# One block for the load and all stages of both layers, with waits on single transfers and producers

**Profile.** One profiled execution on the slowest core, in us unless ns is written; L12 is line 12 of the kernel. 1 busy time (PEld: TensorE's weight loads), 2 busy tenths in 40 slices (PEclk: granted clock), 3 DMA queues, 4 the chain that ended last, 5 costly groups with the idle time before them and its releaser, 6 DMA issues. The chain is left out here.

```text
span 2040.1 us, 34471 instructions
## 1 busy us (share of the span) xinstructions
PE 1961.3 (96%) x14152; PEld 1707.8 (84%) x14152; DVE 1430.2 (70%) x1858; ACT 1088.0 (53%) x1637; POOL 336.3 (16%) x187
## 2 busy tenths in 40 slices
PE   6999998999999999999979999998999989999999
PEld 5888887899788788889869988887998988888887
DVE  5785765675676567666756666765676758999997
ACT  5444672554544444446545554444455447777775
POOL 1660005000264026400140004610000000000000
PEclk9999999999999999999999999998999989999999
DMA  9655430343665366534205446654333318999994
GB/s 359 257 225 186 145 124 24 126 166 124 227 246 208 137 255 245 194 137 166 83 11 202 164 157 251 231 185 112 124 124 120 139 62 325 369 365 378 371 370 192
DMA packets 56246, 402.46 MB, mean 197 GB/s; under 512 B 6360, under 2 KB 6544, under 8 KB 7840
## 3 DMA queue, kind: packets, MB, share of 16 engines
q1 hardware_dynamic: 51504, 370.74, 48.4%
q0 software_dynamic: 4592, 29.58, 4.3%
HBM read 399.23 MB, written 1.06 MB: 196 GB/s over the span
## 5 line engine op out<-in xcount | busy, mean ns | idle before, releaser
L279 DVE TENSOR_TENSOR weights_split<-ring,weights_split 128x1024 fp32r<-128x1024 f32 x696 | 928.6, 1377 | 174.8 <-ACT weights_split L269 174.4
L269 ACT CAST weights_split<-ring 128x1024 fp32r<-128x1024 f32 x696 | 694.5, 1050 | 234.6 <-PE ps L296 217.1
L294 PE MATMUL ps<-weights_split,act_hi 128*128 128x512 f32 (+1 forms) x960 | 358.6, 374 | 22.2 <-DVE weights_split L279 17.2
L295 PE MATMUL ps<-weights_split,act_hi 128*128 128x512 f32 (+1 forms) x960 | 351.8, 366 | 0.0
L296 PE MATMUL ps<-weights_split,act_lo 128*128 128x512 f32 (+1 forms) x960 | 351.8, 366 | 0.0
L294 PE MATMUL ps<-act_hi,weights_split 128*128 128x256 f32 x992 | 291.8, 294 | 9.8 <-PEq L327 4.6
L296 PE MATMUL ps<-act_hi,weights_split 128*128 128x256 f32 x992 | 284.1, 286 | 0.0
L295 PE MATMUL ps<-act_lo,weights_split 128*128 128x256 f32 x992 | 284.1, 286 | 0.0
L294 PEld LDWEIGHTS ps<-weights_split,act_hi 128*128 128x128 f32 x960 | 182.3, 190 | 54.3 <-DVE weights_split L279 17.2
L296 PEld LDWEIGHTS ps<-weights_split,act_lo 128*128 128x128 f32 x960 | 182.0, 190 | 32.4
L295 PEld LDWEIGHTS ps<-weights_split,act_hi 128*128 128x128 f32 x960 | 182.5, 190 | 29.8
(11 more groups left out here) (532 smaller groups left out, 3043.6 us busy)
## 6 DMA issues: line engine op xcount, KB each, us to landing
ring<-stream SPq DMA_DIRECT2D x348, 1024.0 KB, 4.9
stretch<-ada_in POOLq DMA_DIRECT2D x24, 1024.0 KB, 5.5
act_lo_room<-mem_in SPq DMA_DIRECT2D x2, 1024.0 KB, 6.1
consts<-w_consts SPq DMA_DIRECT2D x1, 1376.0 KB, 7.7
x<-x_in SPq DMA_DIRECT2D x1, 1024.0 KB, 4.9
stretch<-mem_in POOLq DMA_DIRECT2D x1, 1024.0 KB, 9.8
bias_t<-bias_scratch POOLq DMA_DIRECT2D x1, 1024.0 KB, 7.2
out<-x SPq DMA_DIRECT2D x4, 256.0 KB, 2.1
```

What stands on the lines that cost most here:

```text
L269: core.nc.scalar.copy(self.hi[:, self.place(i), part], core.slot(chunk)[:, part]).then_inc(self.rounded.sem, 1)
L279: core.nc.vector.tensor_tensor(self.lo[:, self.place(i), part], core.slot(chunk)[:, part], self.hi[:, self.place(i), part].bitcast(F32), A ...
L294: nc.tensor.matmul(out, lhs[0], rhs[0], start=start, stop=False, **kw)
L295: nc.tensor.matmul(out, lhs[0], rhs[1], start=False, stop=False, **kw)
```

**Timings so far.**

| what | value |
|---|---|
| time, median of 3 runs | 2042.1 us |
| span of the profiled execution | 2040.1 us |
| PE busy | 1961.3 us (96%) |
| DVE busy | 1430.2 us (70%) |
| ACT busy | 1088.0 us (53%) |
| DMA traffic in the first fortieth of the span | 359 GB/s |
| DMA traffic, mean | 197 GB/s |

**Task.**

```python
def first_block(x, mem, ...):
    for l in range(DEPTH):                                  # DEPTH = 2
        x = x + 0.5 * swiglu_ffn(rms_norm(x, ffn1_norm_g[l]), ffn1_w_in[l], ffn1_w_out[l])
        proj = rms_norm(x, mix_norm_g[l]) @ w_mix_in[l]
        y_rwkv = rwkv7_time_mix(proj[..., :RWKV_PROJ], ...)
        y_moba = moba_attention(q_m, k_m, v_m, rel_bias)    # the other columns of proj
        x = x + jnp.concatenate([y_rwkv, y_moba], axis=-1) @ w_mix_out[l]
        x = x + memory_cross_attention(rms_norm(x, xattn_norm_g[l]), rms_norm(mem, mem_norm_g[l]), ...)
        x = x + 0.5 * swiglu_ffn(rms_norm(x, ffn2_norm_g[l]), ffn2_w_in[l], ffn2_w_out[l])
    return rms_norm(x, final_norm_g)
```

**Change tried.**

`load_stage` and the ten stages of the two layers share one block, so that the meetings between them are gone. What they had ordered is now ordered by single waits: on each first transfer (x, params, consts, the tables), on the blocks of x as the stage before finishes them (`made_by`, `await_made`), and on named signals of the stage before. The first transfers go in another order: x, params, chunks 0 and 1, consts, chunk 2, the tables, chunks 3 and 4. GpSimd's transfers of a feed-forward stage wait for a used chunk; the first products of `mix_in_stage` go over the blocks of x in the order in which they are finished.

```diff
--- before.py
+++ after.py
...
@@ -221,19 +222,25 @@
             self.fill(sp, c + RING)
 
 
-def load_stage(core, first):
-
-
-    nc = core.nc
-    loaded = core.sig("first_inputs_loaded", 16 * len(first), of_dma=True)
-    with nc.Block(no_gpsimd_drain=True) as block:
-        @block.sync
-        def _(sp):
-            for dst, src in first:
-                sp.dma_start(dst, src).then_inc(loaded.sem, 16)
-            for c in range(RING):
-                core.fill(sp, c)
-            sp.wait_ge(loaded.sem, loaded.at(16 * len(first)))
+def load_stage(core, x, params, consts, table):
+
+    core.x_loaded = core.sig("x_loaded", 16, of_dma=True)
+    core.params_loaded = core.sig("params_loaded", 16, of_dma=True)
+    core.consts_loaded = core.sig("consts_loaded", 16, of_dma=True)
+    core.table_loaded = core.sig("table_inputs_loaded", 16 * len(table), of_dma=True)
+
+    @core.block.sync
+    def _(sp):
+        sp.dma_start(*x).then_inc(core.x_loaded.sem, 16)
+        sp.dma_start(*params).then_inc(core.params_loaded.sem, 16)
+        for c in range(2):
+            core.fill(sp, c)
+        sp.dma_start(*consts).then_inc(core.consts_loaded.sem, 16)
+        core.fill(sp, 2)
+        for dst, src in table:
+            sp.dma_start(dst, src).then_inc(core.table_loaded.sem, 16)
+        for c in range(3, RING):
+            core.fill(sp, c)
 
 
 class Splitter:
@@ -338,7 +345,7 @@
             prod = stretch[:, 5120:5632].rearrange("p (t n) -> p t n", t=TT)
         hid_hi = core.sb("mlp_hidden_hi", [P, 2, 2, S], F32R, ctx=ctx)
         hid_lo = core.sb("mlp_hidden_lo", [P, 2, 2, S], F32R, ctx=ctx)
-        block = ctx.enter_context(nc.Block(no_gpsimd_drain=True))
+        block = core.block
         turned = ps[:, 7, :].rearrange("p (f t) -> p f t", f=2)
 
         @block.sync
@@ -416,7 +423,10 @@
 
             gate_up(0, 0)
             gate_up(0, 1)
+            if start == 0:
+                pe.wait_ge(core.consts_loaded.sem, core.consts_loaded.at(16))
             if table:
+                pe.wait_ge(core.table_loaded.sem, core.table_loaded.at(core.table_loaded.n))
                 table.tensor_row(pe, 7)
             acts.total(pe, 7)
             for j in range(steps - 2):
@@ -448,6 +458,7 @@
         if part or loads:
             @block.gpsimd
             def _(pool):
+                pool.wait_ge(core.used, max(start, 1))
                 for dst, source in loads:
                     nc.gpsimd.dma_start(dst, source).then_inc(core.rest.sem, 16)
                 if table:
@@ -471,6 +482,9 @@
                     act.wait_ge(core.used, used_by(chunks(j - 2)[2]))
                 nc.scalar.copy(hid_hi[:, j % 2, :, :], turned).then_inc(hidden_rounded.sem, 1)
 
+            if start == 0:
+                act.wait_ge(core.x_loaded.sem, core.x_loaded.at(16))
+                act.wait_ge(core.params_loaded.sem, core.params_loaded.at(16))
             acts.round(act, range(acts.begun, 4))
             if split < 1:
                 weights.round(act, 0)
@@ -508,9 +522,9 @@
                 part.scalar(act, part_bank)
             if table:
                 table.scalar_root(act, part_bank)
-            for i in range(ahead.begun if ahead else 0):
-                act.wait_ge(x_final.sem, x_final.at(i + 1))
-                ahead.round(act, [i])
+            if ahead:
+                ahead.made_by(x_final)
+                ahead.round(act, range(ahead.begun))
 
         @block.vector
         def _(dve):
...
@@ -590,8 +605,19 @@
         self.rooted = core.sig(f"act_mean_square_rooted_{turn}", 1)
         self.inverted = core.sig(f"act_root_inverted_{turn}", 1)
 
+    def made_by(self, final):
+
+        self.made = final.sem, final.base
+
+    def await_made(self, eng, blocks):
+        sem, base = self.made
+        eng.wait_ge(sem, base + blocks)
+
     def round(self, act, places):
-        for k in [self.order[i] for i in places]:
+        for i in places:
+            k = self.order[i]
+            if self.made:
+                self.await_made(act, i + 1)
             self.core.nc.scalar.activation(self.hi[:, k, :], self.src[:, k, :], ACT.Copy,
                                            scale=self.gain[:, k:k + 1]).then_inc(self.rounded.sem, 1)
 
...
@@ -799,7 +826,9 @@
 
             def product_chunk(c):
                 weights.await_split(pe, c)
-                if c >= 4:
+                if c < 4:
+                    acts.await_made(pe, c + 5)
+                else:
                     sig, k = chunk_taken(c - 4 if c < 6 else c - 2)
                     pe.wait_ge(sig.sem, sig.at(k))
                 w = weights.parts(c, "p (k n) -> p k n", k=KB)
@@ -807,14 +836,15 @@
                 for m in range(2):
                     if m and 0 <= c - FIRST_TICK - 2 < MAPS:
                         do_transposes(c - FIRST_TICK - 2)
-                    for k in range(KB):
+                    order = BLOCK_ORDER if c == 0 else range(KB)
+                    for k in order:
                         if c == 0 and m == 0:
                             acts.await_block(pe, k)
                         if c in v_part:
                             lhs, mov = [t[:, k, m * P:(m + 1) * P] for t in (hi, lo)], [t[:, k, :] for t in w]
                         else:
                             lhs, mov = [t[:, k, m * P:(m + 1) * P] for t in w], [t[:, k, :] for t in (hi, lo)]
-                        ins = products(nc, out[:, m, :], lhs, mov, k == 0, k == KB - 1)
+                        ins = products(nc, out[:, m, :], lhs, mov, k == order[0], k == order[-1])
                 ins.then_inc(core.used, 1)
 
             def do_scores(i):
...
@@ -1404,6 +1436,7 @@
 
         @block.sync
         def _(sp):
+            sp.wait_ge(core.used, STREAM_AT["xattn_kv", layer][0])
             sp.dma_start(mem, b.mem_in).then_inc(mem_loaded.sem, 16)
 
         @block.scalar
@@ -1462,6 +1495,7 @@
         def _(pe):
             mm = nc.tensor.matmul
 
+            pe.wait_ge(b.products_taken.sem, b.products_taken.at(b.products_taken.n))
             for i in range(4):
                 ins = mm(ps[:, TURN + i // 2, (i % 2) * S:(i % 2 + 1) * S], b.gate_up[:, layer, i * P:(i + 1) * P], M[:, 13, :],
                          start=True, stop=True)
@@ -1546,6 +1580,8 @@
                 if t == TT - 1:
                     ins.then_inc(bv_done.sem, 1)
 
+            pe.wait_ge(b.values_taken.sem, b.values_taken.at(b.values_taken.n))
+            pe.wait_ge(b.tokens_mixed.sem, b.tokens_mixed.at(b.tokens_mixed.n))
             for t in range(TT):
                 transposed(0, v_, t, UPDATE)
             for t in range(TT):
...
@@ -1658,7 +1695,7 @@
             ins.then_inc(bonus_sum.sem, 1)
             from_state(2, St[:, 0])
             pe.wait_ge(state.sem, state.at(2))
-            from_state(3, St[:, 1])
+            from_state(3, St[:, 1]).then_inc(b.core_done.sem, 1)
 
 
 class TablePart:
...
@@ -2387,6 +2424,8 @@
                 nc.scalar.copy(head_hi[:, 2 * i:2 * i + 2, :],
                                ps[:, VALUE, :].rearrange("p (j t) -> p j t", j=2)).then_inc(head_rounded.sem, 1)
 
+            ahead.made_by(x_final)
+            act.wait_ge(b.core_done.sem, b.core_done.at(1))
             weights.round(act, 1)
             weights.round(act, 2)
             for t in range(TT):
@@ -2435,9 +2474,7 @@
             round_head(3)
             for c in range(queries, queries + 3):
                 weights.round(act, c + ways)
-                for k in (2 * (c - queries), 2 * (c - queries) + 1):
-                    act.wait_ge(x_final.sem, x_final.at(k + 1))
-                    ahead.round(act, [k])
+                ahead.round(act, (2 * (c - queries), 2 * (c - queries) + 1))
 
         @block.vector
         def _(dve):
@@ -2506,6 +2543,7 @@
                                         head_hi[:, part, :].bitcast(F32), ALU.subtract).then_inc(head_ready.sem, 1)
 
             weights.subtract(dve, 1)
+            dve.wait_ge(b.core_done.sem, b.core_done.at(1))
             centre_y()
             weights.subtract(dve, 2)
             for c in range(queries):
...
@@ -3472,7 +3510,8 @@
                      (b.gate_up, gate_up), (b.small_w, small_w), (b.router_bias, router_bias), (b.positions, positions)]
             loads = [(t[tuple(slice(None) for _ in t.shape)], src) for t, src in loads]
             loads += [(b.rel_bias, rel_bias), (b.buckets, buckets)]
-            load_stage(core, loads[:3] + loads[-2:])
+            core.block = layers.enter_context(nc.Block(no_gpsimd_drain=True))
+            load_stage(core, *loads[:3], loads[-2:])
             rest = loads[3:-2]
             core.rest = core.sig("inputs_loaded", 16 * len(rest), of_dma=True)
             b.act_room, act_lo = core.shared("act_lo", [P, KB, S], F32R, first)
```

More of the change, by code:

```diff
@@ L159, in __init__ @@
         self.released = self.sem("chunk_released")
+        self.block = None
         self.vchain = Chain(nc.vector, self.sem("vector_chain"))
@@ L584, in __init__ @@
```

(11 more changed lines are left out.)

**Estimate beforehand.** TensorE was taken as the bound, busy for 1961.3 of 2040.1 us, so only its idle time could be won. The start's 4.7 us and the meetings' 10.4 made 15.1 us: 2027 us, between 2022 and 2032.

**After the run.** Change in run time: -1.2%.

The kernel after the change takes 2018.85 us (median of 4 runs, 2011.83 to 2021.35) against 2042.07 us before: a ratio of 0.9883, 95% interval 0.9867 to 0.9898, 23.2 us faster. The prediction was 2027 us with a range of 2022 to 2032; the kernel is faster than that range.

A forecast was written before the change was run, and what follows sets the result against it.

The forecast's parts named there:

- the wait after rwkv: Two meetings before the memory stage: second half of chunk 0 split only at 378.4 us, so 1.0 of 4.2 us won.
- the clock: TensorE's clock level: no term in the prediction, which counted only idle time won at the start and the meetings.
- The start: Load to first matmul: chunk 0 lands at about 9.0 us, first matmul at about 12.5, 4.7 us won.
- the other meetings: Meetings after feed-forward, memory and mix_in: 6.0 of 7.0 us, 2.6 of 2.7, and twice 0.4 us won.
- the prediction's strongest way to a slower kernel: First transfers share engines, chunk 0 lands at about 23 us, start loses 10: 2048 us if stages win 4; slower 0.03.
- Nothing later takes it back: After the start and meetings: the whole 15.1 us stays won, since TensorE is the bound of these stages.

**Why the prediction missed.**

The main cause of the 23.2 us is that TensorE, which works for 96% of the span, no longer stands still where the engines met: 14.8 us of waits at the nine meetings between stages (7.0 after feed-forward, 4.2 after rwkv, 2.7 after memory, 0.9 after mix_in) and 4.6 us at the start are gone from its trace. With the meetings put back and the start kept, the kernel took 2038.66 us, 4.7 us (2.7 to 6.7) below the 2043.33 of before beside it; so the start is worth 4.7 us and the merged stages bring all the rest. A smaller part of that rest is clock: without the meetings TensorE spends less time at the lower of its two clock levels.

Two steps of the prediction failed: its reading of the wait after rwkv, and the clock, which it left out. The start held, in part by luck, and the other meetings were sized a little low.

- **The start held in size, and in part by luck.** The prediction put the first matmul, at 17.19 us before, 4.7 us earlier: it added up landings (x at 5.7 us, params 0.4 later, chunk 0 another 2.9 us later) and the 3.5 us from the first rounding of chunk 0 to the first matmul, and came to 12.5 us; measured 12.55. Chunk 0 was to come last, at 9.0 us, with ScalarE ready for it. In the trace it had landed at 8.80 us by its semaphore, and ScalarE came last: let go by params at 6.17 us, it spent 1.28 us on its table load and 1.70 us on four roundings, and went on to chunk 0 at 9.07 us without a wait. The two paths end within 0.3 us of each other, so the sum fitted either. The 359 GB/s of the sum was low, too: chunk 1 landed 2.5 us after chunk 0, which is 421 GB/s. The transfers of x, params, chunks 0 and 1 and consts landed in the order in which they were issued. The Trainium skill says, in "DMA: Bandwidth & Descriptors", section "Queues, rings and completion order", that on each DMA engine descriptors are consumed in ring order; the trace agrees: with consts and the tables issued ahead of chunk 0, and nothing else changed, the first matmul came at 15.77 us instead of 12.55. That the transfers would share the engines and chunk 0 land with the rest, the prediction's strongest way to a slower kernel, did not happen.
- **The wait after rwkv was read wrongly.** This is the term of the sum that failed. The prediction said that TensorE needs the second half of chunk 0 (the first weights of the memory stage), split by VectorE only just before the first matmul, "so the wait stays", and counted 1.0 us of 4.2 as won. The memory stage asks for halves, though: its first four blocks of channels need only the first half. Before, that half was split at 373.28 + 1.21 = 374.5 us, 4.5 us ahead of the first matmul:

```profile
373.28 1.21 DVE L279 TENSOR_TENSOR weights_split<-ring,weights_split 128x1024 fp32r<-128x1024 f32 x1
```

After the change the first matmul starts 0.4 us before VectorE begins the second half, and the whole 4.2 us are won; with those two meetings alone put back, 4.2 us of waits are back. With that one wait turned into a wait for both halves TensorE stands 1.61 us in each layer, 3.2 us in all: just what this term missed by (4.2 - 1.0). That is read from the trace; the time of that run, 2020.8 us, overlaps the change's. The wait of the meeting had been taken for the wait behind it, without reading what the first product asks for.

- **The other meetings were sized too low.** For feed-forward, memory and mix_in it counted 6.0 + 2.6 + 0.8 = 9.4 us; 10.6 came. The mechanism was right: no wait ahead of their first products is left among TensorE's waits. How much of this the new order of the first products of mix_in brings was not tested alone.
- **The granted clock was not in the sum.** This is the other step that failed: the prediction counted idle time only and put the clock at nothing without a reason. The start and all the waits, 4.6 + 14.8 us, would give 2022.7 us, still inside its range of 2022 to 2032; what lies below, down to 2018.85, is about the clock's size. Before, TensorE's clock fell from 2.4 to 1.2 GHz (to 0.72 in the mean of 6 us) behind four of the seven longer meetings, 1.7 us each; after, behind none, and once elsewhere. In profiled executions that is 5.1 us. Over the runs whose clock is recorded, the deficit, (1 - mean clock) x span, is 28.7 and 29.5 us before (13 and 11 runs), 29.1 with all meetings back (10 runs), and 24.2 after (4 runs, from 18 to 28). Two more kernels without the nine meetings, one with the wait for both halves and one with the first transfers in the old order, have 27.3 and 25.2 (4 runs each). Taken together that is 29.1 us with the meetings (34 runs) and 25.6 without (12 runs), about 3.5 us less. The Trainium skill describes in "TensorE: Matmul & The Clock Gate", section "HAM oscillation — how this bites in real kernels", a kernel in which TensorE waits for transfers again and again, and each wait brings back the slow clock, at a cost beyond the wait. The trace agrees in part: the clock fell behind some waits at meetings, not behind each. With the two meetings after rwkv alone it stayed at 1.00 behind both, and with the three after feed-forward it fell behind two and the deficit of the runs was still 25.3 us. So that the clock loses less without the nine meetings is measured; which of them are at fault, and whether it takes several, stays open.
- **The sum then closes:** 15.1 predicted + 3.2 (rwkv) + 1.2 (other meetings) + 5.1 (clock) = 24.6 against 24.7 us between the profiled executions; with 3.5 for the clock it is 23.0 against 23.2 between the medians. That it closes to a tenth is partly luck: between the profiled executions the idle time fell by 1.7 us more than these places account for, and the busy time by 1.5 us less than the clock would make it. "Nothing later takes it back" held within a microsecond: the first matmul behind the layers comes 25.3 us earlier, the end 24.7.

**What to carry to other kernels.**

Where one engine is busy nearly all the time, list its waits at the meetings of blocks: each can be worth its whole length, as here, if the first instruction behind it asks only for work that was finished before the meeting. To know that, read the waits of that first instruction itself, down to halves of a tile; the last work ahead of the meeting in the trace need not be what it needs. And taking short idle times away from TensorE may give back clock as well, a part that shows neither in the busy share of a window nor in the waits.

**What was not expected of the hardware.**

The same wait does not always bring the half clock. Behind waits of 2.1 us after rwkv the clock was 0.72 twice in the kernel before, once in two with all meetings back, and never with only those two. Behind the waits of 1.3 us after memory it never fell, in six cases. Nor is a meeting needed, or an idle TensorE: after the change the clock fell once, at 966 us, in a window in which TensorE shows as busy throughout (6.00 of 6.00 us). Just before, from 963.46 to 966.06 us, it ran 20 other matmuls of the mix_in stage, most of them small, without a pause:

```profile
963.46 0.86 PE L881 MATMUL ps<-probs_T,y 128*64 128x256 f32 x4
964.25 1.95 PE L915 MATMUL ps<-consts,stretch 128*128 128x2 f32 x16
```

With the first transfers in the old order and no meeting, the clock fell three times in the layers, the first time, at 293 us, behind the same matmuls of mix_in. That these bring the fall is not shown: in the kernel before they ran in both layers, and no fall followed.

The clock also makes most of the spread between runs. After the change the four runs have spans of 2015.4, 2019.6, 2010.1 and 2018.7 us at mean clocks of 0.988, 0.987, 0.991 and 0.986; span x clock is 1991, 1993, 1992 and 1990 us, a spread of 3 us where the spans differ by 9.5. In this product the change is worth what the waits say: its mean is 1991.8 us after and 2012.2 and 2010.2 before (13 and 11 runs), 18.4 to 20.4 us, against 4.6 + 14.8 = 19.4 of idle time. With only the meetings after rwkv, after memory or after feed-forward put back it is 3.6, 3.1 and 5.8 us more than after the change, against waits of 4.2, 2.7 and 7.0. One kernel does not fit: with the wait for both halves it is 0.2 us more, where the trace shows 3.2. The clock is recorded to a thousandth, which is 2 us of the span, so means of four runs are good to about 1 us. The waits in the trace, which repeat to the tenth from kernel to kernel, resolved differences here that the medians of four runs did not.
